# Final RMSNorm of a decoder block: gain first on all columns, row factor last, with a new split of columns and stores

**Trace summary.** The page is one execution under the profiler, slowest core; times in us unless marked ns, Lnnn a source line. Parts: engine busy times, 40 slices in busy tenths (PEclk is TensorE's granted clock), DMA queues, the critical chain, the costliest instruction groups (busy, mean ns, idle before and its releaser), DMA issues.

```text
span 417.2 us, 5490 instructions
## 1 busy us (share of the span) xinstructions
PE 408.1 (98%) x2136; PEld 345.8 (83%) x2136; DVE 268.6 (64%) x282; ACT 207.9 (50%) x263; POOL 45.2 (11%) x32
## 2 busy tenths in 40 slices
PE   7999999999999999999999999999999999999993
PEld 7888888888888888888888888888888888888882
DVE  2875855555768879557588588655566566555515
ACT  5954535433655656494544464444444444444414
POOL 0065120000004314200240000000000000000001
PEclk9999999999999999999999999999999999999997
DMA  8998765666633442846338468765556666650002
GB/s 261 358 348 275 254 200 197 201 203 201 201 102 102 152 150 102 295 160 202 102 101 252 151 191 276 238 195 178 176 183 189 192 196 201 201 201 0 0 1 101
DMA packets 52321, 76.02 MB, mean 182 GB/s; under 512 B 1328, under 2 KB 38480, under 8 KB 52304
## 3 DMA queue, kind: packets, MB, share of 16 engines
q1 hardware_dynamic: 52144, 75.71, 55.9%
q10 hardware_dynamic: 160, 0.07, 0.1%
HBM read 74.73 MB, written 1.05 MB: 182 GB/s over the span
## 4 chain that ended last, share of the span: by engine, by line
PE 96%; DMA 1%; issue 1%; DVE 0%; ACT 0%; POOLq 0%; POOL 0%; DVEq 0%
PE pair L982 30%; PE pair L1014 18%; PE pair L983 15%; PE heads L1217 10%; PE work L1217 5%; PE retv L1217 5%; PE pair L986 5%; PE pair L985 2%; DMA nat_b<-x_dram 1%; PE heads L1083 1%; PE work L1102 1%; PE heads L1091 1%; PE work L1109 0%; PE retv L1130 0%; PE retv L1120 0%
## 5 line engine op out<-in xcount | busy, mean ns | idle before, releaser
L625 DVE TENSOR_TENSOR w_lo<-w_raw,w_hi 128x2048 fp32r<-128x2048 f32 x65 | 153.3, 2362 | 45.0 <-ACT w_hi L387 44.9
L387 ACT CAST w_hi<-w_raw 128x2048 fp32r<-128x2048 f32 x65 | 123.8, 1910 | 24.2 <-PE pair L1014 22.1
L982 PE MATMUL pair<-act_b,w_hi 128*128 128x512 f32 x280 | 100.5, 398 | 0.0
L982 PE MATMUL pair<-act_a,w_hi 128*128 128x512 f32 x224 | 82.1, 406 | 0.0
L983 PE MATMUL pair<-act_b,w_lo 128*128 128x256 f32 x280 | 78.6, 281 | 0.0
L1014 PE MATMUL pair<-w_hi,act_a 128*128 128x512 f32 x224 | 69.9, 390 | 0.0
L983 PE MATMUL pair<-act_a,w_lo 128*128 128x256 f32 x224 | 62.8, 280 | 0.0
L982 PEld LDWEIGHTS pair<-act_b,w_hi 128*128 128x128 f32 x280 | 52.7, 188 | 11.4
L983 PEld LDWEIGHTS pair<-act_b,w_lo 128*128 128x128 f32 x280 | 52.9, 189 | 1.7
L982 PEld LDWEIGHTS pair<-act_a,w_hi 128*128 128x128 f32 x224 | 42.2, 188 | 10.3 <-issue 1.3
L1014 PEld LDWEIGHTS pair<-w_hi,act_a 128*128 128x128 f32 x224 | 42.1, 188 | 8.9 <-issue 0.2
(11 more groups left out here) (149 smaller groups left out, 499.6 us busy)
## 6 DMA issues: line engine op xcount, KB each, us to landing
w_raw<-w_in_dram SPq DMA_DIRECT2D x24, 1024.0 KB, 5.1
w_raw<-w_up_dram SPq DMA_DIRECT2D x16, 1024.0 KB, 5.5
w_raw<-w_down_dram SPq DMA_DIRECT2D x16, 1024.0 KB, 5.0
w_raw<-w_ret_o_dram SPq DMA_DIRECT2D x4, 1024.0 KB, 4.9
w_raw<-w_out_dram SPq DMA_DIRECT2D x4, 1024.0 KB, 5.0
w_raw<-w_in_dram SPq DMA_DIRECT2D x4, 512.0 KB, 8.1
w_raw<-w_moba_o_dram SPq DMA_DIRECT2D x2, 1024.0 KB, 5.2
nat_b<-x_dram SPq DMA_DIRECT2D x2, 512.0 KB, 5.6
```

The source lines that it names most:

```text
L387: nc.scalar.copy(w_hi[:, slot, :], w_raw[:, slot, :]).then_inc(hi_made, 1)
L625: nc.vector.tensor_tensor(w_lo[:, slot, :], w_raw[:, slot, :], w_hi[:, slot, :].bitcast(F32), ALU.subtract).then_inc(lo_made, 1)
L982: nc.tensor.matmul(*whole, start=(k == 0), stop=False)
```

**Starting point.**

| what | value |
|---|---|
| time, median of 3 runs | 418.48 us (418.47 to 418.68) |
| profiled execution: its time | 418.79 us |
| profiled execution: its span | 417.2 us |
| TensorE busy | 408.1 us, 98% of the span |
| VectorE / ScalarE busy | 268.6 / 207.9 us |
| first piece of x3 starts (VectorE) | 406.32 us |
| last scaling starts (VectorE and ScalarE) | 413.13 us |
| `gained`, 128x512 on VectorE | 682 ns |
| a DMA issue on ScalarE (start of the kernel) | 0.44 and 0.64 us |
| a DMA issue on SyncE, stores | 332 to 433 ns |

**Reference program.**

```python
def rms_norm(x, g):
    y = x * lax.rsqrt(jnp.mean(x * x, axis=-1, keepdims=True) + NORM_EPS)
    return y * g

    h2 = rms_norm(x, norm2_g[layer])
    x = x + jnp.square(jax.nn.relu(h2 @ w_up[layer])) @ w_down[layer]
return rms_norm(x, normf_g)
```

**Change tried.** All four pieces are multiplied by the gain on VectorE (`gained(m)`, now per piece), ahead of the row factor. The row factor is then applied to columns 0 to 383 by ScalarE and to columns 384 to 1023 by VectorE, with a plain `tensor_scalar` in place of the `scalar_tensor_tensor` on 512 columns. ScalarE issues the store of its 384 columns itself, behind its scaling; SyncE issues the store of the other 640. The order of VectorE's steps changes too.

```diff
--- before.py
+++ after.py
@@ -15,6 +15,7 @@
 D = 1024
 KD = D // P
 RET_HEADS, RET_V = 4, 256
+ACT_COLS = 384
 HEAD_PAIRS = 4
 MOBA_HEADS, MOBA_DIM = 8, 64
 EPS = 1e-6
@@ -333,10 +334,8 @@
             load(*LAST_A, long, w_down_v[:, 28:30, :])
             load(*LAST_B, long, w_down_v[:, 30:32, :])
             for t in range(2):
-                for n, made in enumerate((y_first, y_second)):
-                    sp.wait_ge(made, t + 1)
-                    sp.dma_start(out_v[:, t, 512 * n:512 * n + 512], nat_b[:, t, 512 * n:512 * n + 512]
-                                 ).then_inc(y_stored, 16)
+                sp.wait_ge(y_second, t + 1)
+                sp.dma_start(out_v[:, t, ACT_COLS:D], nat_b[:, t, ACT_COLS:D]).then_inc(y_stored, 16)
             sp.wait_ge(y_stored, 64)
 
         @block.gpsimd
@@ -594,20 +593,23 @@
             def y(t):
 
                 act.wait_ge(x3_rstd, t + 1)
-                act.wait_ge(x3_gained, t + 1)
-                nc.scalar.activation(nat_b[:, t, 0:512], nat_b[:, t, 0:512], ACT.Copy, scale=rstd[:, 6 + t:7 + t]
-                                     ).then_inc(y_first, 1)
+                act.wait_ge(x3_gained, 2 * t + 1)
+                nc.scalar.activation(nat_b[:, t, 0:ACT_COLS], nat_b[:, t, 0:ACT_COLS], ACT.Copy,
+                                     scale=rstd[:, 6 + t:7 + t]).then_inc(y_first, 1)
+                act.wait_ge(y_first, t + 1)
+                act.dma_start(out_v[:, t, 0:ACT_COLS], nat_b[:, t, 0:ACT_COLS]).then_inc(y_stored, 16)
 
 
             for t in range(2):
                 if t == 1:
                     y(0)
-                for n in range(2):
-                    act.wait_ge(x3_made, 2 * t + n + 1)
-                    if t or n:
-                        act.wait_ge(x3_sq, 2 * t + n)
-                    nc.scalar.activation(junk[:, 0:512], nat_a[:, t, 512 * n:512 * n + 512], ACT.Square,
-                                         accum_out=sq[:, 2 * t + n:2 * t + n + 1]).then_inc(x3_sq, 1)
+                for m in (2 * t, 2 * t + 1):
+                    a = 512 * (m % 2)
+                    act.wait_ge(x3_made, m + 1)
+                    if m:
+                        act.wait_ge(x3_sq, m)
+                    nc.scalar.activation(junk[:, 0:512], nat_a[:, t, a:a + 512], ACT.Square,
+                                         accum_out=sq[:, m:m + 1]).then_inc(x3_sq, 1)
             y(1)
 
         @block.vector
@@ -923,46 +925,50 @@
             link(nc.vector.reciprocal(rstd[:, 4:6], ms[:, 4:6]))
 
             dve.wait_ge(gf_loaded, 16)
-            def x3(t, n):
-                dve.wait_ge(down_made, 2 * t + n + 1)
-                part = slice(512 * n, 512 * n + 512)
-                nc.vector.scalar_tensor_tensor(out=nat_a[:, t, part], in0=bank[2 * t + n][:, :],
+            def x3(m):
+                t, part = m // 2, slice(512 * (m % 2), 512 * (m % 2) + 512)
+                dve.wait_ge(down_made, m + 1)
+                nc.vector.scalar_tensor_tensor(out=nat_a[:, t, part], in0=bank[m][:, :],
                                                scalar=rstd[:, 4 + t:5 + t], in1=nat_b[:, t, part],
                                                op0=ALU.mult, op1=ALU.add).then_inc(x3_made, 1)
 
-            def gained(t):
-
-                dve.wait_ge(x3_made, 2 * t + 1)
-                nc.vector.tensor_tensor(nat_b[:, t, 0:512], nat_a[:, t, 0:512], gf[:, 0:512], ALU.mult
+            def gained(m):
+
+                t, part = m // 2, slice(512 * (m % 2), 512 * (m % 2) + 512)
+                dve.wait_ge(x3_made, m + 1)
+                nc.vector.tensor_tensor(nat_b[:, t, part], nat_a[:, t, part], gf[:, part], ALU.mult
                                         ).then_inc(x3_gained, 1)
 
             def y(t):
 
                 dve.wait_ge(x3_rstd, t + 1)
-                nc.vector.scalar_tensor_tensor(out=nat_b[:, t, 512:D], in0=nat_a[:, t, 512:D], scalar=rstd[:, 6 + t:7 + t],
-                                               in1=gf[:, 512:D], op0=ALU.mult, op1=ALU.mult).then_inc(y_second, 1)
-
-            def mean(t, n):
-
-                dve.wait_ge(x3_sq, 2 * t + n + 1)
-                mean_of_t = ms[:, 6 + t:7 + t]
-                if n == 0:
-                    link(nc.vector.tensor_scalar(mean_of_t, sq[:, 2 * t:2 * t + 1], 1.0 / D, EPS, ALU.mult, ALU.add))
+                dve.wait_ge(x3_gained, 2 * t + 2)
+                nc.vector.tensor_scalar(nat_b[:, t, ACT_COLS:D], nat_b[:, t, ACT_COLS:D], rstd[:, 6 + t:7 + t], None,
+                                        ALU.mult).then_inc(y_second, 1)
+
+            def mean(m):
+
+                dve.wait_ge(x3_sq, m + 1)
+                mean_of_t = ms[:, 6 + m // 2:7 + m // 2]
+                if m % 2 == 0:
+                    link(nc.vector.tensor_scalar(mean_of_t, sq[:, m:m + 1], 1.0 / D, EPS, ALU.mult, ALU.add))
                 else:
-                    nc.vector.scalar_tensor_tensor(out=mean_of_t, in0=sq[:, 2 * t + 1:2 * t + 2], scalar=1.0 / D,
+                    nc.vector.scalar_tensor_tensor(out=mean_of_t, in0=sq[:, m:m + 1], scalar=1.0 / D,
                                                    in1=mean_of_t, op0=ALU.mult, op1=ALU.add).then_inc(x3_ms, 1)
 
-            x3(0, 0)
-            x3(0, 1)
+            x3(0)
+            x3(1)
             gained(0)
-            mean(0, 0)
-            mean(0, 1)
-            x3(1, 0)
+            mean(0)
+            gained(1)
+            mean(1)
+            x3(2)
             y(0)
-            x3(1, 1)
-            gained(1)
-            mean(1, 0)
-            mean(1, 1)
+            gained(2)
+            mean(2)
+            x3(3)
+            gained(3)
+            mean(3)
             y(1)
 
         @block.tensor
```

**Estimate beforehand.** The prediction took TensorE to bound the kernel up to its last product, then a serial tail of about 7 us. Its terms, +1.7 us for the late fourth piece and -0.5 us at the end, gave +1.2 us: 419.6 us, range 418.9 to 420.2.

**Outcome.** About level: a run takes 0.35% more time than it did.

The changed kernel takes 420.17 us (median of 7 runs, 420.03 to 420.56) against 418.68 us for the kernel before (7 runs, 418.47 to 419.21): ratio 1.0035, 95% interval 1.0024 to 1.0046. It is slower by 1.5 us, 0.35%. The span of the profiled execution grew from 417.2 to 418.6 us.

What follows compares the result with a forecast made beforehand.

Steps and rivals of the forecast that it cites:

- TensorE sets the time up to its last product, and only the tail changes: Whole kernel: TensorE bounds it up to its last product; the change acts only in the serial tail of about 7 us.
- The second mean stands behind a multiply, about 0.36 us late: VectorE, tail: mean(1) behind gained(1), a 0.68 us multiply, runs about 0.36 us later; y(0) released at about 410.38, not 410.02.
- ScalarE's issue delays its next square: ScalarE, tail: after y(0), about 0.61 us, it issues a transfer, 0.4 us, putting the square of piece 2 at about 411.5.
- The fourth piece of x3 stands behind the wait for that square, in all 1.7 us late: VectorE, tail: x3(3) behind mean(2) starts at about 412.4, not 410.69; y(1) near 414.8, not 413.13; 1.7 us late.
- The plain scaling of 640 columns takes about 0.54 us: VectorE, y(1): about 0.54 us for 640 columns, drawn from 343 ns on 256 columns and nearly double rate.
- The end gives back 0.5 us, because landing stays at 2.0 to 2.4 us: Last stores: issued side by side about 0.65 us after y(1) begins, not 1.17; landing 2.0 to 2.4 us; saves about 0.5 us.

**Why the prediction was right, and which term was off.**

The changed kernel is slower because the last piece of x3 is made later. **The fourth piece stands behind a mean that waits for a square of ScalarE, and ScalarE comes to that square late because it issues a transfer first.** With the piece moved ahead of that mean the last scaling came 0.92 us sooner, and with the transfer given to SyncE 0.61 us sooner. Counted from the first piece of x3, the last scaling starts after 8.57 us instead of 6.81 us, 1.76 us lost. 0.36 us come back between the last scaling and the end of the span, and 0.20 us more are lost outside the span. The measured difference is 1.49 us (420.17 against 418.68).

- **TensorE sets the time up to its last product, and only the tail changes: right.** The first piece of x3 starts at 406.25 us, before at 406.32.
- **The second mean stands behind a multiply, about 0.36 us late: right.** The row factor releases the first scaling 4.13 us behind the first piece of x3 instead of 3.70, so 0.43 us. This is what the extra multiply ahead of that mean costs. With the mean put ahead of the multiply, and a piece of x3 beside GpSimd's power, the first scaling came at 3.70 us again.
- **ScalarE's issue delays its next square: right, and confirmed alone.** The kernel before, with nothing changed but that ScalarE issues its own stores, starts its last scaling 0.61 us later and takes 419.53 us. The changed kernel with only its first such store given to SyncE reaches its last scaling 0.61 us sooner and takes 419.62 us.
- **The fourth piece of x3 stands behind the wait for that square, in all 1.7 us late: right.** It started at 412.45 us instead of 410.69, with VectorE idle for 0.73 us in front of the small mean ahead of it. With the piece moved ahead of that mean, and nothing else changed, the last scaling came 0.92 us sooner and the kernel took 419.71 us.
- **The plain scaling of 640 columns takes about 0.54 us: right**, 0.55 us measured, against 0.75 us for the two-factor form on 512 columns. The row it was drawn from, 343 ns on 256 columns, shows a length and no rate by itself.
- **The end gives back 0.5 us, because landing stays at 2.0 to 2.4 us: the term that was mis-sized.** The last issue does start 0.53 us sooner after the scaling (0.64 us instead of 1.17), but the store issued last landed in 2.7 us instead of 2.4 (2.6 instead of 2.2 in the median of all four), and 0.36 us was left. In the kernel before with equal halves issued side by side the last store landed in 2.9 us, and the end won 0.05 us. A second cost was put at nothing: the time outside the span grew from 1.57 to 1.77 us, so that the end gave back 0.16 us in all. It grew by as much (to 1.80 us) in the kernel before with nothing changed but that ScalarE issues its own stores, so it comes with ScalarE's stores; why stays open. In all these traces ScalarE's stores landed in 2.7 to 2.8 us, while SyncE's beside them took from 2.3 to 3.0; whether the pairing or ScalarE's issue lengthens them stays open. The Trainium skill, page "DMA: Bandwidth & Descriptors", section "Issuing engines are not separate DMA queues", says that transfers started by different engines run on the same 16 DMA engines and interleave, so that only the time to start them is saved. The traces agree in that no more than this was won: 0.53 us sooner at the start (0.39 of it without the shorter scaling, by the kernel with equal halves), and 0.36 us at the end of the span.

The measured 420.17 us lies only 0.03 us inside the range of 418.9 to 420.2, which is partly luck. The forecast of 419.6 us was 0.57 us short: 0.29 because the sum was 1.2 us where 1.49 was measured, 0.20 because it was added to 418.48 us while the later median of the kernel before is 418.68, and 0.08 because 418.48 + 1.2 is 419.68.

What the prediction did not say: putting the order right does not make the change free. With the new split of columns kept, but the small steps put ahead of the multiplies, the fourth piece of x3 put right behind the first scaling, and the first store given to SyncE, the kernel took 419.14 us, still 1.0015 times the kernel before (interval 1.0005 to 1.0025), and its last scaling still came 0.68 us later. Of this, 0.29 us are left by the extra multiply in front of the fourth piece, and 0.38 us are GpSimd, whose power took 0.94 us instead of 0.56 beside a multiply of two SBUF tiles. These 0.38 us come of this order alone; in the changed kernel the power took 0.56 us. The end gave 0.36 us back here too, and 0.2 us were lost outside the span.

**What to carry to other kernels.**

In a tail where the engines hand work to each other, look at what stands in front of the piece that is made last: a tiny step that waits for another engine, placed ahead of it, cost 0.92 us here with no more work on any engine. A transfer issued by a computing engine takes that engine's time and the wait for its own result, 0.60 us in the middle of the tail; give it to an idle engine. Behind the last work of the computing engine such an issue delays no other step, but with equal halves it won only 0.05 us up to the end of the span, and lost 0.2 us outside it: count how much sooner the last issue starts, less what is lost in landing, and compare the times and not only the spans. And when a small step of GpSimd lies on the path, look at what VectorE does beside it: 0.38 us hung on that here.

**What the runs showed of the hardware.**

- GpSimd's power on 128x1 values took 0.56 us, but 0.94 us when VectorE had begun a multiply of two SBUF tiles (0.69 us) 0.16 to 0.17 us before it; beside an operation with one input from PSUM and one from SBUF it took 0.56 us, in the same trace, of a kernel that had one power beside each. So moving the mean ahead of that multiply won 0.43 us for the start of the power (3.11 us behind the first piece of x3 instead of 3.54) and lost 0.38 of it again. The Trainium skill, page "SBUF — State Buffer", section "SBUF: two separate sides", says that VectorE and GpSimd share one pair of ports as an exclusive lock, which a VectorE operation with two SBUF inputs takes for its whole length against a GpSimd operation that reads SBUF, as the power does. The trace agrees in direction. The power ended 0.42 us behind the end of the multiply (410.45 against 410.03), less than the 0.56 us that it takes undisturbed, so a part of it ran beside the multiply.
- Of two stores issued within 0.1 us of each other by two engines, ScalarE's landed in 2.7 to 2.8 us and SyncE's in 2.3 to 3.0 us; stores issued one behind the other by SyncE landed in 2.0 to 2.4 us. An issue on ScalarE took 0.36 to 0.39 us, on SyncE 0.33 to 0.43 us.
- In the kernels in which ScalarE issued one or two stores of the output, the time lay 1.75 to 1.84 us above the span in all 43 runs, in the kernel before 1.51 to 1.60 us in all 26. No run shows what fills it.
- `tensor_scalar` from SBUF to SBUF on 640 float32 columns took 0.55 us and `tensor_tensor` on 512 took 0.68 us. From the lengths on 256 columns (343 ns in the kernel before, and 410 ns, there with an input from PSUM) the first grows by 0.55 ns for each further column, the second by 1.06 ns: an estimate from two lengths each, by which the one with a single tile as input passes its columns at nearly twice the rate.
